# Weight preparation ahead of a wait for GpSimd at four mixers' beginnings, and the end of the feed-forwards rearranged

### Which function is being tuned?

```python
for i in range(4):
    h = x * (1 + scale[0]) + shift[0]
    y = (mlstm, swa, hgrn2, diff)[i](h, ...)      # h @ w_in, the mixer, @ w_out
    x = layer_norm(ALPHA * x + (1 + gate[0]) * y, ln_g[i, 0], ln_b[i, 0])
    h = x * (1 + scale[1]) + shift[1]
    y = (silu(gu[..., :2816]) * gu[..., 2816:]) @ ffn_w_out[i]     # gu = h @ ffn_w_in[i]
    x = layer_norm(ALPHA * x + (1 + gate[1]) * y, ln_g[i, 1], ln_b[i, 1])
# shift, scale and gate: cond @ ada_w[i] + ada_b[i], a vector product of the whole ada_w
```

### Which lines change?

The two waits for GpSimd (and for the other of ScalarE and VectorE) that stood ahead of every mixer go into the mixers, as `normed(i)`. In the first mixer the place stays the same. In the other three, ScalarE first prepares the weight piece that the mixer's first product calls for; in the second mixer VectorE does the same with a modulation step ahead of it, in the third it does the small steps of the lower bounds and then the piece, and in the fourth the piece alone.

At the ends of the first five feed-forwards the second half of a weight rest goes from between the additions to x to a place behind the first two scaled tiles of the norm (ahead of the close, where there is no norm). ScalarE gets one more load of the exp table ahead of the last weight pieces; the one in the norm's `root` stays.

```diff
--- before.py
+++ after.py
@@ -1377,6 +1377,8 @@
                         ahead("dn", f, i - 1)
                     if f == 0 and i == SETUP_AT:
                         setup()
+                if f < 5:
+                    exp_set()
                 ahead("dn", f, N_UP - 2)
                 for z in range(KT // 2):
                     norm.before(z)
@@ -1587,8 +1589,14 @@
                 act.wait_ge(*at("dve_step", "lam_sums"))
                 act.e.activation(rows[:, 402:404], rows[:, 400:402], ACT.Exp).then_inc(*up("act_step", "lam_exp"))
 
+            def normed(i):
+
+                act.wait_ge(*book.closed("dve", ("norm", 4 + 2 * i)))
+                act.wait_ge(*book.closed("pool", ("norm", 4 + 2 * i)))
+
             def mlstm():
                 q = Mlstm
+                normed(0)
                 exp_set()
                 for kind, dst, sc in (("mq", q.q, HD), ("mk", q.k, 1.0)):
                     for j in range(2):
@@ -1645,6 +1653,8 @@
                     ahead("sq", j)
                     rope_out(("sq", j), q.q[:, 2 * j:2 * j + 2, :], 64 ** -0.5)
 
+                ahead("sq", 0)
+                normed(1)
                 q_piece(0)
                 ahead("skv")
                 act.wait_ge(*at("pe_piece", "skv"))
@@ -1677,6 +1687,8 @@
                 q = Hgrn
                 act.wait_ge(*at("dve_step", "lb_less"))
                 act.e.activation(q.ex, q.ex, ACT.Exp).then_inc(*up("act_step", "lb_exp"))
+                ahead("hf", 0)
+                normed(2)
                 for j in range(4):
                     ahead("hf", j)
                     bank = bank_of[("piece", "hf", j)]
@@ -1753,6 +1765,8 @@
                     else:
                         ahead("dv", j)
 
+                ahead("dq", 0)
+                normed(3)
                 for n in range(3):
                     piece(n, 0)
 
@@ -1798,8 +1812,6 @@
             for l in range(2):
                 hybrid(l)
             for i, mixer in enumerate((mlstm, swa, hgrn, diff)):
-                act.wait_ge(*book.closed("dve", ("norm", 4 + 2 * i)))
-                act.wait_ge(*book.closed("pool", ("norm", 4 + 2 * i)))
                 mixer()
                 out_project(("mo", i), Norm(5 + 2 * i, lambda i=i: at("pe_piece", "mo", i, 3)))
                 ffn(2 + i, i, False, Norm(6 + 2 * i, lambda i=i: at("pe_piece", "gt", 2 + i, N_UP - 1)))
@@ -1925,7 +1937,8 @@
                     s = self.s
                     dve.e.tensor_tensor(t1[:, t, :], x[:, t, :], bank_of[("squares", s)][:, 0:S], ALU.mult).then_inc(*up("dve_norm", s, t))
 
-                def end(self, apart=False):
+                def end(self, meanwhile=None, apart=False):
+
                     s = self.s
                     self.variance()
                     v, z = bank_of[("squares", s)][:, 0:S], pair_sum
@@ -1938,7 +1951,7 @@
                     after(("dve_step", s, "newton", 2))
                     if apart:
                         return
-                    self.tiles()
+                    self.tiles(meanwhile)
 
                 def first_tiles(self, k):
 
@@ -1950,8 +1963,10 @@
                     self.scaled(2 * k)
                     self.scaled(2 * k + 1)
 
-                def tiles(self):
+                def tiles(self, meanwhile=None):
                     for t in range(KT):
+                        if t == 2 and meanwhile:
+                            meanwhile()
                         self.scaled(t)
                     book.close("dve", ("norm", self.s))
 
@@ -2017,7 +2032,9 @@
                 def finish(self, t, out):
                     add_to_x(self.s, t, self.gate, out)
 
-                def end(self):
+                def end(self, meanwhile=None):
+                    if meanwhile:
+                        meanwhile()
                     book.close("dve", ("norm", self.s))
 
             def out_project(tag, norm):
@@ -2065,9 +2082,9 @@
                     after(("pe_piece", "dn", f, N_UP - 1) if z == KT // 2 - 1 else ("pe_down", f, z))
                     for j in range(2):
                         norm.finish(2 * z + j, banks_a[:, z, j * S:(j + 1) * S])
-                    if z in (1, 2) and f < 5:
-                        rest_of_half(z - 1)
-                norm.end()
+                    if z == 1 and f < 5:
+                        rest_of_half(0)
+                norm.end((lambda: rest_of_half(1)) if f < 5 else None)
 
             def rope(dst, cos, sin, *tag):
                 n = dst.shape[1]
@@ -2342,8 +2359,14 @@
                 after(("pe_small", "lam"))
                 dve.e.tensor_copy(Setup.neg_lam, bank_of[("lam",)][:, 0:1]).then_inc(*up("dve_step", "neg_lam"))
 
+            def normed(i):
+
+                dve.wait_ge(*book.closed("act", ("norm", 4 + 2 * i)))
+                dve.wait_ge(*book.closed("pool", ("norm", 4 + 2 * i)))
+
             def mlstm():
                 q = Mlstm
+                normed(0)
                 for kind in ("mq", "mk"):
                     for j in range(2):
                         piece_begins(kind, j)
@@ -2424,8 +2447,9 @@
                 def q_rope(j):
                     rope(q.q[:, 2 * j:2 * j + 2, :], cos16, sin16, "sq", j)
 
+                q_piece(0)
+                normed(1)
                 after(("act_step", "sin16"))
-                q_piece(0)
                 ahead("skv")
                 q_rope(0)
                 after(("act_out", "sk"), ("pe_piece", "skv"))
@@ -2603,8 +2631,6 @@
             for l in range(2):
                 hybrid(l)
             for i, mixer in enumerate((mlstm, swa, hgrn, diff)):
-                dve.wait_ge(*book.closed("act", ("norm", 4 + 2 * i)))
-                dve.wait_ge(*book.closed("pool", ("norm", 4 + 2 * i)))
                 mixer()
                 ada_until(2 + i, 20)
                 out_project(("mo", i), Layer(5 + 2 * i))
```

### Where does the old version spend its time?

The page is one execution under the profiler, slowest core; times in us unless marked ns, Lnnn a source line. Parts: engine busy times, 40 slices in busy tenths (PEclk is TensorE's granted clock), DMA queues, the critical chain, the costliest instruction groups (busy, mean ns, idle before and its releaser), DMA issues.

```text
span 2495.0 us, 43892 instructions
## 1 busy us (share of the span) xinstructions
PE 2357.3 (94%) x18576; PEld 2242.9 (90%) x18576; DVE 1743.3 (70%) x2798; ACT 1206.8 (48%) x1858; POOL 372.5 (15%) x362
## 2 busy tenths in 40 slices
PE   3999989999999899998999989999999999889998
PEld 3898979999989899987999869999998999778997
DVE  5775878878757778768776677765887754675444
ACT  3454454555545464553544455444644534456433
POOL 1020120011201210010400204002002301203001
PEclk9999989999999899989999999999999999999999
DMA  7664756765657768754477434874732665322552
GB/s 290 233 238 149 282 214 253 287 254 211 213 184 253 261 229 303 271 195 152 155 301 270 186 119 166 296 267 184 276 130 102 256 221 183 119 102 102 189 185 83
DMA packets 74262, 521.58 MB, mean 209 GB/s; under 512 B 8234, under 2 KB 8398, under 8 KB 13010
## 3 DMA queue, kind: packets, MB, share of 16 engines
q1 hardware_dynamic: 74066, 518.77, 57.1%
HBM read 517.68 MB, written 1.05 MB: 208 GB/s over the span
## 4 chain that ended last, share of the span: by engine, by line
PE 83%; DVE 9%; DMA 3%; ACT 3%; POOL 1%; issue 1%; SPq 0%; POOLq 0%; DVEq 0%; ACTq 0%
PE banks_b L469 17%; PE banks_b L471 16%; PE banks_b L470 16%; PE banks_a L628 5%; PE banks_a L630 5%; PE banks_a L629 5%; PE banks_b L517 2%; PE banks_b L518 2%; PE banks_b L519 2%; DVE w L1828 2%; PE banks_b L500 2%; PE banks_b L501 1%; PE banks_b L506 1%; PE banks_a L663 1%; PE banks_a L549 1%
## 5 line engine op out<-in xcount | busy, mean ns | idle before, releaser
L1828 DVE TENSOR_TENSOR w<-raw,w 128x1024 fp32r<-128x1024 f32 (+1 forms) x716 | 836.1, 1209 | 413.3 <-ACT w L1247 413.1
L469 PE MATMUL banks_b<-h,w 128*128 128x256 f32 x3208 | 925.9, 289 | 22.2 <-POOL h L2623 9.3
L471 PE MATMUL banks_b<-h,w 128*128 128x256 f32 x3208 | 914.8, 285 | 0.0
L470 PE MATMUL banks_b<-h,w 128*128 128x256 f32 x3208 | 914.8, 285 | 0.0
L1247 ACT ACTIVATE w<-raw 128x1024 fp32r<-128x1024 f32 (+1 forms) x716 | 693.3, 1017 | 343.3 <-PE banks_a L630 102.9
L469 PEld LDWEIGHTS banks_b<-h,w 128*128 128x128 f32 x3208 | 622.8, 194 | 29.9 <-issue 16.7
L470 PEld LDWEIGHTS banks_b<-h,w 128*128 128x128 f32 x3208 | 623.1, 194 | 3.0 <-issue 2.9
L471 PEld LDWEIGHTS banks_b<-h,w 128*128 128x128 f32 x3208 | 622.6, 194 | 0.0
L1849 DVE CUSTOM_DVE_ANT_0 raw<-raw,c_rows 128x1024 f32<-128x1024 f32 x272 | 359.5, 1358 | 15.1 <-POOL x L2651 8.7
L628 PE MATMUL banks_a<-y,w 128*128 128x256 f32 x1056 | 299.9, 284 | 0.4 <-DVE w L1828 0.4
L630 PE MATMUL banks_a<-y,w 128*128 128x256 f32 x1056 | 298.9, 283 | 0.0
(11 more groups left out here) (374 smaller groups left out, 3247.0 us busy)
## 6 DMA issues: line engine op xcount, KB each, us to landing
raw<-in_ada_w SPq DMA_DIRECT2D x96, 1024.0 KB, 5.0
raw<-in_ffn_in SPq DMA_DIRECT2D x88, 1024.0 KB, 5.0
raw<-in_w_up SPq DMA_DIRECT2D x44, 1024.0 KB, 5.0
raw<-in_ffn_out SPq DMA_DIRECT2D x44, 1024.0 KB, 4.9
raw<-in_w_in SPq DMA_DIRECT2D x40, 1024.0 KB, 4.9
raw<-in_w_ada SPq DMA_DIRECT2D x40, 1024.0 KB, 4.9
raw<-in_w_mg SPq DMA_DIRECT2D x24, 1024.0 KB, 5.0
raw<-in_w_down SPq DMA_DIRECT2D x22, 1024.0 KB, 4.9
```

The costliest lines, as they stand in the source:

```text
L469: pe.e.matmul(out, w[:, k, 0, c], act[:, k0 + k, 0, :], start=(k == 0), stop=False)
L470: pe.e.matmul(out, w[:, k, 0, c], act[:, k0 + k, 1, :], start=False, stop=False)
L471: m = pe.e.matmul(out, w[:, k, 1, c], act[:, k0 + k, 0, :], start=False, stop=(k == kts - 1))
L1828: dve.e.tensor_tensor(lo, raw, hi.bitcast(F32), ALU.subtract).then_inc(*up("dve_w_lo", t, z))
```

### How fast was the old version?

| | |
|---|---|
| time, median of 3 runs | 2498.66 us (2495.6 to 2501.48) |
| profiled execution, its own time | 2496.87 us |
| its span | 2495.0 us |
| TensorE matmuls busy | 2357.3 us (94%) |
| VectorE busy | 1743.3 us (70%) |
| ScalarE busy | 1206.8 us (48%) |
| GpSimd busy | 372.5 us (15%) |
| mean granted TensorE clock | 0.977 of full speed |
| chain that ended last | TensorE 83%, VectorE 9%, DMA 3%, ScalarE 3%, GpSimd 1% |

### What was expected?

TensorE (94% busy) was taken to bound the kernel; 3.7 + 1.5 + 0.3 - 0.5 = 5.0 us faster gave 2493.6 us, range 2486.5 to 2500.5.

### Faster or slower?

Run time stayed within half a per cent, down by 0.2%.

| | before | after |
|---|---|---|
| time, median of 20 runs | 2498.4 us (2492.96 to 2501.53) | 2493.2 us (2488.32 to 2499.13) |
| ratio | | 0.998, 95% interval 0.9973 to 0.9986 |

The kernel became 5.2 us faster, and the interval (3.5 to 6.7 us, of 2498.4) keeps clear of no change. These are the page's first lines of after, with the two groups of weight preparation (columns as on the page: busy us, share, instructions; then busy and mean ns, idle before and its releaser).

A forecast was written before the change was run, and what follows sets the result against it.

The forecast's parts named there:

- its two large terms: The gains forecast at two mixers' beginnings: 3.7 us at the third and 1.5 us at the second.
- Third mixer, forecast 3.7 us: At its beginning: first weight rest ready in time, next one bounds 2.6 us earlier, plus about 1 us: 3.7 us faster.
- 1 us of slack: In the third mixer's row of weight rests, about 1 us to be gained beyond the 2.6 us.
- Second mixer, forecast 1.5 us: At its beginning: 1.5 us won of a 5.4 us wait for key copies; first queries' eviction comes later by GpSimd's delay.
- its way to a slower kernel: VectorE's work delays GpSimd's low halves of h, about 2 us in each of five norms: 2508 us; slower by over 0.2%: 0.11.
- GpSimd delayed by VectorE, forecast 1.7 us for one rest: At mixer beginnings: GpSimd's x updates beside a prepared 2.35 us weight rest make the wait for GpSimd end 1.7 us later.
- Fourth mixer, forecast 0.3 us won: At its beginning: the eviction is saved a 2.0 us rounding and gets 1.7 us of delay: 0.3 us faster.
- Feed-forward ends, forecast 0.5 us lost: Half rest (1.2 us) moved behind ScalarE's tiles, table load (1.28 us) added off the path: together 0.5 us lost.

### Why the sum was right and its two large terms were not

The kernel took 2493.2 us where 2493.6 us were forecast. That is closer than the terms deserve.

**The main cause.** At the third mixer's beginning TensorE stood idle for 6.5 us, until VectorE had made the rest (the low part) of one weight piece, and VectorE had not begun on it until GpSimd's updates of x were through. With the piece prepared ahead of that wait in this mixer alone, the kernel took 2492.97 us against 2498.66 us (ratio 0.9977); with everything else of the change and not this, 2498.95 us (0.9997). As far as these runs can tell, the third mixer is the whole gain.

**Third mixer, forecast 3.7 us: right mechanism, too small.** The forecast was that the first rest would be ready in time and the next would bound, about 2.6 us earlier than before, with 1 us of slack (the time from when that next rest was ready to when TensorE came to it). TensorE did wait at the next one, for 2.5 us. The traces put that rest 2.1 us earlier (1754.48 before, 1755.45 after, less the 3.1 us by which after was behind ahead of the mixer). The slack was what was mis-sized. Before, after its 6.5 us of idleness, TensorE ran at the lower clock. First, of before, the first matmul of the third and of the fourth piece:

```profile
1751.94 0.55 PE L469 MATMUL banks_b<-h,w 128*128 128x256 f32 x1 [6.47 <-DVE w L1828]
...
1760.14 0.28 PE L469 MATMUL banks_b<-h,w 128*128 128x256 f32 x1
```

Then windows of before, and below them of after (window, its length, busy us of TensorE's matmuls, its weight loads, VectorE, ScalarE and GpSimd, then the granted clock, DMA share and GB/s):

```profile
1752.00:1757.50 5.50, 5.50 (x26) 5.50 (x27) 5.47 (x11) 2.33 (x4) 0.00 (x0) 0.51 0.85 357
1757.50:1765.00 7.50, 7.50 (x65) 7.50 (x64) 7.40 (x16) 5.11 (x6) 0.00 (x0) 1.00 0.85 286
```

```profile
1748.00:1754.40 6.40, 6.30 (x53) 6.09 (x51) 3.27 (x8) 3.21 (x5) 3.16 (x6) 1.00 0.48 165
...
1756.80:1759.30 2.50, 2.48 (x12) 2.50 (x13) 2.47 (x6) 0.83 (x1) 0.00 (x0) 0.52 0.76 223
```

A clock of 0.51 is the lower level, 1.2 GHz, with 26 matmuls in 5.5 us where the full 2.4 GHz has 53 in 6.4 us. The third piece took 8.1 us before and 5.6 us after, by the starts of its matmuls. After, TensorE began the fourth piece 1.4 us after the start of its rest; before, by the same measure, that rest was ready at 1755.9 us and TensorE came at 1760.1 us. The slack was 4.3 us, of which 2.4 us came from the lower clock, and not 1 us. So the fourth piece began 6.4 us earlier (2.1 and 4.3). After the new wait of 2.5 us the clock fell again (0.52), which gave 1.6 us back: 4.8 us remain at the beginning.

Another 0.9 to 1.1 us came at this mixer's end, in each kernel in which both engines prepare this piece ahead of the wait, and in none of the others. There TensorE's wait for GpSimd is 1.6 us before and 0.6 us after. Before, the lower clock was granted behind that wait (0.62 in the 4.3 us from 1899.7 us), and after, ahead of it (0.58 in the 2.8 us from 1894.5 us), so that the slow stretch seems to have used up part of the wait. This was not tried by an experiment.

**Second mixer, forecast 1.5 us: wrong, it lost 0.3 us.** The forecast counted 1.7 us of delay for GpSimd, from the weight rest alone. The modulation step that now runs ahead of the wait fell on GpSimd's low halves of h. The forecast had named such a delay only as its way to a slower kernel, at 2 us in each of five norms; of the mixers it came in this one alone. GpSimd and ScalarE of before there:

```profile
1431.59 4.31 POOL L2651 TENSOR_SCALAR x<-t,norm_gains 128x256 f32<-128x256 f32 x8
...
1437.84 0.58 ACT L1260 ACTIVATE arena<-banks_b 128x512 f32<-128x512 f32 x1
```

GpSimd, ScalarE and VectorE of after:

```profile
1431.79 4.84 POOL L2649 TENSOR_TENSOR h<-rope_tmp,h 128x256 fp32r<-128x256 f32 x3 [0.26 <-ACT rope_tmp L1271]
1436.62 5.30 POOL L2677 TENSOR_SCALAR x<-t,norm_gains 128x256 f32<-128x256 f32 x8
...
1441.95 0.60 ACT L1260 ACTIVATE arena<-banks_b 128x512 f32<-128x512 f32 x1 [6.37 <-POOL x L2677]
...
1432.55 1.75 DVE L1861 CUSTOM_DVE_ANT_0 raw<-raw,c_rows 128x1024 f32<-128x1024 f32 x1
...
1443.63 2.36 DVE L1840 TENSOR_TENSOR w<-raw,w 128x1024 fp32r<-128x1024 f32 x2 [5.92 <-ACT w L1247]
```

The last three low halves took 4.84 us where they took 2.7 us before (0.73 us each), and the updates 5.30 us where they took 4.31 us; the modulation step's second half took 1.75 us beside them, and 1.22 us before. Less the 2.9 us that after was behind there, GpSimd ended 3.1 us later than before (1441.92 against 1435.90). The first queries' eviction (ScalarE's copy of them out of PSUM) stands behind its end, and it came 1.2 us later than before although ScalarE no longer rounds ahead of it. ScalarE's next rounding stands behind that eviction, and VectorE sat idle for 5.92 us until it had the first half of it. So TensorE waited 1.0 us for a low half, and for the key copies 4.5 us where it had waited 5.4 us, and went on 0.4 us later than before. With VectorE's part behind the wait again the low halves and the updates ran as before, and this mixer lost 0.1 us and not 0.3 us.

**Fourth mixer, forecast 0.3 us won: near it, the trace has 0.1 us lost, and the reason is shown.** ScalarE's 2.0 us of rounding came ahead of the wait and GpSimd's end went back by as much: its updates took 6.34 us and not 4.31 us.

```profile
2135.96 6.34 POOL L2677 TENSOR_SCALAR x<-t,norm_gains 128x256 f32<-128x256 f32 x8
```

With VectorE's rest put behind the wait again in this mixer alone, the kernel took 2489.97 us against 2500.23 us (ratio 0.9954), and TensorE waited 1.2 us for the eviction and not 3.2 us. Without the long wait the clock stays up too, which is why the trace has 3.0 us won and not 2.0 us. The stretch after the wait, in before and in the kernel in which only ScalarE runs ahead (3.2 us won there):

```profile
2145.60:2150.00 4.40, 4.37 (x18) 3.79 (x19) 4.40 (x5) 4.24 (x5) 0.00 (x0) 0.61 0.53 160
```

```profile
2142.30:2146.30 4.00, 4.00 (x28) 3.52 (x29) 4.00 (x5) 4.00 (x5) 0.00 (x0) 1.00 0.37 43
```

**GpSimd delayed by VectorE, forecast 1.7 us for one rest: 2.0 to 2.1 us, near it.** The eight updates took 6.43 us and 6.34 us beside one rest of two instructions, and 4.34 us in each of the three mixers when VectorE's work was kept out. The Trainium skill, SBUF — State Buffer, section "Who interferes with whom", says that a VectorE instruction with two SBUF inputs contends with a GpSimd instruction that reads SBUF, over a port pair that only one of them can hold at a time. The traces agree, with 2.0 to 2.1 us lost beside 2.35 and 2.59 us of such work.

**Feed-forward ends, forecast 0.5 us lost: no effect seen.** With the feed-forward ends alone changed the kernel took 2498.74 us against 2498.66 us. The interval, 2.0 us faster to 2.7 us slower, does not exclude 0.5 us, but no stretch of the whole change's trace shows such a loss: from 905 to 1420 us it is 0.1 us faster. The table load was added, not moved, as forecast:

```profile
L1234 ACT ACT_TABLE_LOAD  x25: 1283/1283/1283, 16.9 to 2476.1; - x25
```

There were 20 of them before. Each load takes 1.28 us, also where the one before it at this line was only 10.7 us ago (1407.17 and 1417.88 us), and none is in the chain of work that ended last. The Trainium skill, ScalarE: Activation LUTs, section "What ACT_TABLE_LOAD costs", gives about 1283 ns for the load itself, and this trace agrees.

So 2.0 us too little for the third mixer, with its end, stand against 1.8 us too much for the second; of the small terms, the fourth mixer had 0.4 us too much and the feed-forward ends a loss of 0.5 us that no trace shows. That the sum of 5.0 us came out is in good part luck: two errors of about 2 us each cancelled.

### What carries over to other kernels?

Ahead of a wait, put the work of an engine that does not slow down the one that is waited for: ScalarE's rounding ran ahead and GpSimd's updates kept their 4.34 us, while VectorE's two-input rest put off GpSimd's end by 2.0 to 2.1 us, nearly its own length. Whether that pays is decided by what comes next on TensorE's path: if it is the prepared piece itself, preparing wins (4.8 us at the third mixer); if what comes next stands behind the wait, the delay takes all or more of the gain (fourth and second). So the choice is made place by place: with VectorE's rest ahead of the wait in the third mixer and behind it in the fourth, the gain was 10.3 us (ratio 0.9954) and not 5.2 us (0.998). And a wait of TensorE can cost more than its length: look at the granted clock behind it before a slack is taken from the row.

### What was not expected of the hardware?

- One wait of 6.5 us cost about 2.4 us more behind it, since the next piece took 8.1 us and not 5.6 us (granted clock 0.51). A wait of 2.5 us was also followed by 0.52, but the same engine went on at 1.00 behind one of 1.2 us in the fourth mixer.
- VectorE can be slowed too, by less: a rest of two instructions took 2.35 us alone and also beside the x updates in the third mixer, 2.59 us beside them in the fourth and 2.88 us in the second, beside low halves and the first updates:

```profile
1434.83 2.88 DVE L1840 TENSOR_TENSOR w<-raw,w 128x1024 fp32r<-128x1024 f32 x2
...
2136.13 2.59 DVE L1840 TENSOR_TENSOR w<-raw,w 128x1024 fp32r<-128x1024 f32 x2 [3.28 <-ACT w L1247]
```
